# Even block with keys and queries projected first, Fourier tiles last, and a two-tile turn lag

### Which function is being tuned?

```python
def split(t):                                  # h @ w_in, or hc @ w_in
    f = t[..., :F]                             # F = 512
    q = _rms(t[..., F:F + QW].reshape(Bt, Lt, WIN_Q_HEADS, HEAD_DIM), q_g)
    k = _rms(t[..., F + QW:F + QW + KW].reshape(Bt, Lt, WIN_KV_HEADS, HEAD_DIM), k_g)
    v = t[..., F + QW + KW:].reshape(Bt, Lt, WIN_KV_HEADS, HEAD_DIM)
    return f, q, k, v
f, q, k, v = split(h @ w_in)
fc, qc, kc, vc = split(hc @ w_in)
q = _rope_2d(q, ang_row, ang_col)              # latent tokens alone
k = _rope_2d(k, ang_row, ang_col)
o = jnp.concatenate([_fourier_mix(f), _window_attention(q, k, v, kc, vc, sink)], axis=-1) @ w_out
oc = jnp.concatenate([_fourier_mix(fc), _ctx_attention(qc, kc, vc, sink)], axis=-1) @ w_out
```

### Which lines change?

The projection's tiles come in the order keys, queries, queries, Fourier, Fourier. In the even block a tile is turned when two more tiles' products are done instead of one; the last query tile is turned, and copied out, inside the Fourier stage (at its third step). VectorE's scaling, gain, rotation and copies of keys take both blocks of 128 tokens in one instruction where there were two, and the rotation's sine products take both halves in one. The constants from `na_mask` on (1,600 of the 2,880 KB) are loaded apart, ahead of the seventeenth tile of the first feed-forward stage, under a semaphore of their own.

```diff
+CONST_REST = CONST_AT["na_mask"][0]
...
-        qkv([("f", 0), ("f", 1), ("q", 0), ("q", 1), ("k", 0)], lambda o: ("ev_in", o),
+        qkv([("k", 0), ("q", 0), ("q", 1), ("f", 0), ("f", 1)], lambda o: ("ev_in", (4, 2, 3, 0, 1)[o]),
             (1, 1, 1, 1, 0) if ctx else (), which="ev", who=who)
...
+        def last_q_tile(ph):
+
+            before = plan[plan.index(ph) - 1]
+            j = max(j for j, (kind, *_) in enumerate(before["tiles"]) if kind == "q")
+            return ph["at"]["q"] - 1, (before["at"]["t"] + j) % RING
...
                 if t == 14:
-                    sp.dma_start(consts[:, CONST_HEAD:], consts_in[:, CONST_HEAD:]).then_inc(consts_loaded, 16)
+                    part = slice(CONST_HEAD, CONST_REST)
+                    sp.dma_start(consts[:, part], consts_in[:, part]).then_inc(consts_loaded, 16)
+                if t == first_ffn + 16:
+                    sp.dma_start(consts[:, CONST_REST:], consts_in[:, CONST_REST:]).then_inc(rest_loaded, 16)
...
             def qkv(ph):                                      # TensorE; ScalarE's is changed alike
...
-                waiting = columns = None
+                lag = 2 if ph["which"] == "ev" else 1
+                columns, waiting, done = None, [], 0
...
-                    if waiting is not None:
-                        turn(ph, *waiting)
-                        waiting = None
+                    done += 1
+                    if waiting and waiting[0][0] <= done - lag and (lag == 1 or done < 5):
+                        turn(ph, *waiting.pop(0)[1])
                     if kind in "qk":
-                        waiting = (q, staging[:, slot, :])
+                        waiting.append((done, (q, staging[:, slot, :])))
                         q += 1
...
             def fourier(ph):                                  # TensorE; ScalarE copies out there
                 f = ph["at"]["fo"]
                 pe.wait_ge(consts_loaded, 16)
                 pe.wait_ge(v_evac, RING + ph["at"]["ea"])
-                pe.wait_ge(q_staged, ph["at"]["q"])
                 pe.wait_ge(ada_evac, sum(k == "ada" for k, *_ in tiles[:ph["at"]["t"]]))
                 for g in range(5):
+                    if g == 2:
+                        last_q, slot = last_q_tile(ph)
+                        turn(ph, last_q, stage[:, slot, :])
...
+                        inv = head_inv[:].rearrange("p (b h o) -> p b h o", b=2, o=1).broadcast_to([P, 2, 4, HD])
+                        link(V.tensor_tensor(st.rearrange("p (b h) d -> p b h d", b=2), ps[:, bank:bank + 2, 0:T]
+                                             .rearrange("p b (h d) -> p b h d", d=HD), inv, ALU.mult))
                         ev_finish(ph, kind, slot, bank, who)
...
             def ev_finish(ph, kind, slot, bank, who):         # VectorE
...
+                ins = V.tensor_tensor(heads, heads, gain, ALU.mult)
                 if who == "lat":
+                    link(ins)
+                    cos = con("ev_cos").rearrange("p (b o d) -> p b o d", b=2, o=1).broadcast_to([P, 2, nh, HD])
+                    sin = con("ev_sin").rearrange("p (b o r x d) -> p b o r x d", b=2, o=1, r=2, x=2)
...
+                    link(V.tensor_tensor(ra, heads, cos, ALU.mult))
                     for b in range(2):
-                        link(V.tensor_tensor(ra, st4[:, b, 0:nh], cos, ALU.mult))
...
                         for y in range(2):
-                            for r in range(2):
-                                sn = sin[:, r:r + 1, y, :].broadcast_to([P, nh, 16])
-                                link(V.tensor_tensor(rb[:, :, r, y, :], x[:, :, r, 1 - y, :], sn, ALU.mult))
-                        ins = V.tensor_tensor(st4[:, b, 0:nh], ra,
-                                              rope_t[:, 1, 0:nh * HD].rearrange("p (h d) -> p h d", d=HD), ALU.add)
+                            sn = sin[:, b, :, :, y, :].broadcast_to([P, nh, 2, 16])
+                            link(V.tensor_tensor(xb[:, :, :, y, :], x[:, :, :, 1 - y, :], sn, ALU.mult))
+                    ins = V.tensor_tensor(heads, ra, rb, ALU.add)
                 if kind == "k":
-                    for b in range(2):
-                        link(V.tensor_copy(st4[:, b, 3], st4[:, b, 1]))
...
+                    link(ins)
+                    link(V.tensor_copy(st4[:, :, 3], st4[:, :, 1]))
+                    link(V.tensor_copy(st4[:, :, 2], st4[:, :, 1]))
+                    ins = V.tensor_copy(st4[:, :, 1], st4[:, :, 0])
                 ins.then_inc(q_staged, 1)
```

More of the change, by code:

```diff
@@ L397, in two_blocks_kernel @@
         consts_loaded = sem("consts_loaded")
+        rest_loaded = sem("rest_loaded")
         stored = sem("stored")
@@ L773, in qkv @@
                         columns = (m, bank + 1)
-                        if waiting is not None:
-                            turn(ph, *waiting)
-                            waiting = None
+                        if lag == 1 and waiting:
+                            turn(ph, *waiting.pop(0)[1])
                         continue
@@ L1201, in norm, with evac @@
                           scale=par("norm_w", ph["w"] * C + c)).then_inc(n_hi, 1)
+            def evac(ph, q, tile):
+                which, who = ph["which"], ph["who"]
+                act.wait_ge(q_turned, q + 1)
+                kind, g, *j = tile
+                for c in range(2):
+                    src = ps[:, pair(ph, 3) + q % 2, c * T:c * T + T]
+                    if which == "ev" and kind == "k":
+                        dst = (ev_k if who == "lat" else ev_kc)[:, c, :]
+                        ins = A(dst, src, ACT.Copy)
+                    elif which == "ev":
+                        ins = A(qT[:, 2 * g + c, :], src, ACT.Copy, scale=0.125)
+                    elif which == "od":
+                        dst = (qT if kind == "q" else kT if who == "lat" else kcT)[:, 2 * g + c, :]
+                        ins = A(dst, src, ACT.Copy, scale=od_q_gain[:] if kind == "q" else par("od_k_g"))
+                    else:
+                        ins = A((dq if kind == "q" else dk)[:, 4 * g + 2 * j[0] + c, :], src, ACT.Copy,
+                                scale=0.125 if kind == "q" else 1.0)
+                ins.then_inc(q_evac, 1)
             def qkv(ph):
@@ L1207, in qkv @@
                 normed = which != "dil"
[L1208 to L1226, removed]
+                lag = 2 if which == "ev" else 1
+                waiting, done = [], 0
                 for j, tile in enumerate(ph["tiles"]):
@@ L1233, in qkv @@
                         ada_row_of(at["t"] + j, bank)
-                        if waiting is not None:
-                            evac(*waiting)
-                            waiting = None
+                        if lag == 1 and waiting:
+                            evac(ph, *waiting.pop(0)[1])
                         continue
@@ L1260, in qkv @@
                         A(dv[:, g, :, jj * 256:jj * 256 + 256], both, ACT.Copy).then_inc(v_evac, 1)
-                    if waiting is not None:
-                        evac(*waiting)
-                        waiting = None
+                    done += 1
+                    if waiting and waiting[0][0] <= done - lag and (lag == 1 or done < 5):
+                        evac(ph, *waiting.pop(0)[1])
                     if kind in "qk":
-                        waiting = (q, tile)
+                        waiting.append((done, (q, tile)))
                         q += 1
-                if waiting is not None:
-                    evac(*waiting)
+                if lag == 1 and waiting:
+                    evac(ph, *waiting.pop(0)[1])
             def fourier(ph):
@@ L1272, in fourier @@
                 for g in range(5):
+                    if g == 2:
+                        evac(plan[plan.index(ph) - 1], last_q_tile(ph)[0], ("q", 1))
                     if g < 4:
@@ L1567, in qkv @@
                     inv = head_inv[:].rearrange("p (h o) -> p h o", o=1).broadcast_to([P, 8, HD])
-                    for b in range(2):
[L1569 to L1572, removed]
-                    if which == "od":
+                    if which == "od":
+                        for b in range(2):
+                            ins = V.tensor_tensor(st[:, 4 * b:4 * b + 4], ps[:, bank + b, 0:T].rearrange(
+                                "p (h d) -> p h d", d=HD), inv[:, 4 * b:4 * b + 4], ALU.mult)
+                            if b == 0:
+                                link(ins)
                         ins.then_inc(q_staged, 1)
                     else:
+                        inv = head_inv[:].rearrange("p (b h o) -> p b h o", b=2, o=1).broadcast_to([P, 2, 4, HD])
+                        link(V.tensor_tensor(st.rearrange("p (b h) d -> p b h d", b=2), ps[:, bank:bank + 2, 0:T]
+                                             .rearrange("p b (h d) -> p b h d", d=HD), inv, ALU.mult))
                         ev_finish(ph, kind, slot, bank, who)
@@ L1585, in ev_finish @@
```

(39 more changed lines are left out.)

### Where does the old version spend its time?

The page is one execution under the profiler, slowest core; times in us unless marked ns, Lnnn a source line. Parts: engine busy times, 40 slices in busy tenths (PEclk is TensorE's granted clock), DMA queues, the critical chain, the costliest instruction groups (busy, mean ns, idle before and its releaser), DMA issues.

```text
span 2858.5 us, 46060 instructions
## 1 busy us (share of the span) xinstructions
PE 2645.6 (93%) x19758; PEld 2416.8 (85%) x19758; DVE 1496.8 (52%) x2075; ACT 1301.3 (46%) x1793; POOL 443.0 (15%) x539
## 2 busy tenths in 40 slices
PE   6789997999999899999999868999999899999999
PEld 4579886898897799998898858979898798889897
DVE  2454455544555544835544975445545544835544
ACT  3443345433456543444533555444555533444533
POOL 0021110211105321304120001200000121304120
PEclk7889999999999999999999989999999999999999
DMA  7446643466448355434455404554243355435453
GB/s 294 162 175 252 242 162 108 188 235 237 147 149 113 103 196 205 172 125 171 162 190 199 148 10 157 196 176 177 104 145 122 111 192 200 173 121 184 162 192 140
DMA packets 67961, 478.82 MB, mean 168 GB/s; under 512 B 7920, under 2 KB 8112, under 8 KB 11440
## 3 DMA queue, kind: packets, MB, share of 16 engines
q1 hardware_dynamic: 63936, 464.85, 44.6%
q0 software_dynamic: 3824, 11.05, 2.7%
HBM read 474.79 MB, written 1.08 MB: 166 GB/s over the span
## 4 chain that ended last, share of the span: by engine, by line
PE 81%; DVE 8%; DMA 4%; ACT 3%; issue 2%; POOL 2%; SPq 0%; DVEq 0%; ACTq 0%; POOLq 0%
PE ps L953 19%; PE ps L621 12%; PE ps L622 12%; PE ps L623 12%; PE ps L651 5%; PE ps L653 5%; PE ps L652 5%; DVE cv L1794 3%; DMA bias_raw<-rel_bias_dram 2%; DMA w_raw<-weights_dram 2%; PE ps L869 1%; PE ps L891 1%; PE ps L699 1%; PE ps L661 1%; PE ps L855 1%
## 5 line engine op out<-in xcount | busy, mean ns | idle before, releaser
L1425 DVE TENSOR_TENSOR w_lo<-w_raw,w_hi 128x2048 fp32r<-128x2048 f32 x389 | 895.9, 2305 | 729.8 <-ACT w_hi L1098 729.2
L1098 ACT ACTIVATE w_hi<-w_raw 128x2048 fp32r<-128x2048 f32 x389 | 744.5, 1914 | 453.6 <-PE ps L953 340.8
L621 PE MATMUL ps<-H_hi,w_hi 128*128 128x256 f32 x3168 | 890.8, 281 | 18.0 <-POOL H_lo L1902 11.9
L622 PE MATMUL ps<-H_lo,w_hi 128*128 128x256 f32 x3168 | 883.6, 279 | 0.0
L623 PE MATMUL ps<-H_hi,w_lo 128*128 128x256 f32 x3168 | 883.3, 279 | 0.0
L621 PEld LDWEIGHTS ps<-H_hi,w_hi 128*128 128x128 f32 x3168 | 600.8, 190 | 32.7 <-issue 19.0
L623 PEld LDWEIGHTS ps<-H_hi,w_lo 128*128 128x128 f32 x3168 | 601.7, 190 | 0.0
L622 PEld LDWEIGHTS ps<-H_lo,w_hi 128*128 128x128 f32 x3168 | 600.4, 190 | 0.0
L651 PE MATMUL ps<-w_hi,H_hi 128*128 128x256 f32 x1248 | 355.4, 285 | 6.2 <-POOL H_lo L1902 4.1
L652 PE MATMUL ps<-w_lo,H_hi 128*128 128x256 f32 x1248 | 350.4, 281 | 0.0
L653 PE MATMUL ps<-w_hi,H_lo 128*128 128x256 f32 x1248 | 350.2, 281 | 0.0
(11 more groups left out here) (219 smaller groups left out, 2778.8 us busy)
## 6 DMA issues: line engine op xcount, KB each, us to landing
w_raw<-weights_dram SPq DMA_DIRECT2D x437, 1024.0 KB, 4.8
Y<-rows_in_dram POOLq DMA_DIRECT2D x9, 512.0 KB, 4.3
gate_row<-gate_rows POOLq DMA_DIRECT2D x6, 512.0 KB, 4.8
bias_raw<-rel_bias_dram POOLq DMA_DIRECT2D x32, 96.0 KB, 5.8
consts<-consts_in_dram SPq DMA_DIRECT2D x1, 2880.0 KB, 13.6
Y<-ctx_in_dram SPq DMA_DIRECT2D x1, 1024.0 KB, 10.3
X<-x_in_dram SPq DMA_DIRECT2D x1, 1024.0 KB, 8.2
out_dram<-X SPq DMA_DIRECT2D x2, 512.0 KB, 2.7
```

Of the source, the lines that this page charges most:

```text
L621: mm(out, whi[:, cols], hi, start=first, stop=False, skip_group_check=True)
L622: mm(out, whi[:, cols], lo, start=False, stop=False, skip_group_check=True)
L1098: return nc.scalar.activation(*a, **k)
L1425: V.tensor_tensor(w_lo[:, slot, :], w_raw[:, slot, :], whole(w_hi)[:, slot, :], ALU.subtract).then_inc(lo_done, 1)
```

### How fast was the old version?

| What | Value |
|---|---|
| median of three runs | 2862.26 us |
| the profiled execution, its own time | 2860.63 us |
| its span in the trace | 2858.5 us |
| mean granted TensorE clock | 0.965 |
| TensorE matmul busy | 2645.6 us (93%) |
| VectorE busy | 1496.8 us (52%) |
| ScalarE busy | 1301.3 us (46%) |
| GpSimd busy | 443.0 us (15%) |

### Did it help?

The edit saved 0.74% of the run time.

The changed kernel takes 2839.85 us (median of 6 runs, 2834.56 to 2847.07) against 2861.15 us before (6 runs, 2856.11 to 2865.9): 0.9926 of the time, 95% interval 0.9905 to 0.9947, so 21 us faster, between 15 and 27 by the interval. The profiled execution took 2844.8 us, its span is 2842.7 us.

What follows compares the result with a forecast made beforehand. TensorE was taken to set the pace in both projections, yet stand waiting for weights and VectorE. Savings of 27 us, less about 1 us for the second load and 1 to 2 for splits, gave 2836 us, between 2825 and 2847.

Steps and rivals of the forecast that it cites:

- The constants: Context's projection: weights queue behind the constants' load; cutting it from 2,880 to 1,280 KB saves 4.6 us.
- The transposes' waits: Both projections: TensorE's waits for VectorE at six transposes shrink, saving 10.8 (key tails), 5.6 (queries), 2.9 us (latent queries).
- The step that split the longest wait: Context's projection: wait until low halves are ready at 75.96 us is the load's; 3.1 us up to the transpose is saved.
- The clock: Fourier stages after both projections: granted clocks of 0.86 and 0.82 cost 4.6 us; with gaps gone, 3 us saved.
- The splits behind the chains: VectorE's splits of the last Fourier tiles stand behind key and query chains: 1 to 2 us lost in the latent stretch.
- the merged rotary: VectorE's merged rotary instructions shorten VectorE alone and pay only through the splits of the last Fourier tiles; no separate size.
- the feared loss of 30 us: Splits wait whole chains, 5 us at three tiles per token block, ending near 2866 us; slower by over 0.2%: chance 0.02.
- The second load: Feed-forward stage: the separate load of 1,600 KB of constants costs about 1 us felt.

### Why was the prediction right?

Forecast were 2836 us within 2825 to 2847, from a sum of 27 us saved and some 3 us lost, taken off the profiled execution's 2860.63 us. Measured were 2839.85 us, 21 us faster, and 2834.92 us in a second set, 0.9918 of the time before. Below, a "projection" lasts from its first product to the first Fourier matmul.

**The main cause.** TensorE no longer stands at the transposes of keys and queries, and the two projections went from 58.2 to 39.9 us and from 45.0 to 35.1 us. Before, TensorE waited 26.5 us in six transposes (12.3, 11.3 and 2.9) for VectorE's scaling, gain, rotation and copies; about 5.6 of them were the constants' load, for with that load split and nothing else changed 20.9 us were left. With the key tile first, the Fourier tiles last and two tiles between a tile and its turn, it waits at none of them in either projection. With the constants left in one load, the new order, the distance and the merged instructions took the context's projection from 58.2 to 46.6 us and the latent one from 45.0 to 36.3 us. The merged instructions are a small part of it: with VectorE's work per block again the projections took 41.3 and 37.0 us. The order alone is not enough: with turns one tile later, 10.8 us of waits came back at the transposes, and the projections took 48.1 and 38.9 us. Two tiles of distance in the old order were not tried.

**The constants: 4.6 us forecast.** Split alone, they shortened the context's projection by 5.7 us (one weight tile landed 6.25 us after its issue instead of 10.66), in the changed kernel by 6.7 us, about 1 of which is the clock of the first products. This is the right size, and the lesser cause: the split alone gave 0.9979 of the time, not told apart from 1.

**The transposes' waits: 10.8, 5.6 and 2.9 us forecast, 19.3 together.** Shown are 11.6 us in the context and 8.7 in the latent tokens with the constants left together, 20.3, with the clock inside the projections and the merged instructions in it. The step that split the longest wait (8.8 us) between the load and VectorE held: with the constants apart it was 3.0 us, near the 3.1 that the forecast left to VectorE. VectorE works in program order, and the query's chain stood behind the split of a tile whose weights had not landed.

**The clock: 3 us forecast.** The Fourier stages run at a granted clock of 1.00, at 0.86 and 0.82 before; by the first attention matmul they are 0.9 and 1.5 us shorter, 2.4 in all, with a transpose of 0.4 us added to each. Behind the gaps of 5 and 7 us that the key tile left, those stages began at the lower level (1.2 GHz; the granted clock from 103.5 to 106.5 and from 446 to 449 us is 0.54 and 0.50); with the gaps gone they stay at the upper (2.4 GHz). The Trainium skill, "TensorE: Matmul & The Clock Gate", section "What's actually happening", has the lower clock as the state that activity releases; the trace agrees, four transposes of the latent keys taking 1.11 us behind the gap and 0.60 us without it.

**The splits behind the chains: 1 to 2 us lost forecast, none measured.** In the latent projection TensorE waits for no low half of a Fourier tile, in either profiled execution of the change. The context's Fourier tiles wait 1.8 us for theirs, but these splits stand behind a load of weights: VectorE had been idle for 3.5 us ahead of each. With VectorE's work per block again, one split in the latent projection kept TensorE waiting for 1.6 us, and a transpose for 0.4. So the merged rotary does pay through the splits, as forecast, by some 2 us, and it is what kept this loss away; in the total it can't be measured. For the same reason the feared loss of 30 us, whole chains ahead of the splits, did not come.

**The second load: 1 us lost forecast, 1 to 3 measured.** In 65 us of the feed-forward stage around it TensorE is busy 63.2 us, in the same 65 us before 64.6 (windows of the changed kernel, then of the kernel before):

```profile
205.00:270.00 65.00, 63.22 (x577) 59.43 (x576) 27.47 (x25) 24.02 (x25) 10.85 (x19) 1.00 0.68 265
222.00:287.00 65.00, 64.60 (x590) 60.97 (x590) 27.82 (x25) 24.30 (x26) 12.12 (x21) 1.00 0.64 248
```

From the context's second normalisation to the latent one's first scaling, it is 217.3 us with the constants apart and 214.1 us with them together in the changed kernel. Put alone on the kernel before, the second load cost nothing there (214.9 against 215.2 us).

**What the forecast did not have.** The projections and Fourier stages give 30.6 us, more than the 27 summed. Some of it goes again at once: the code between the context's Fourier stage and the latent projection takes 4.2 us more than before (289.4 against 285.2), about half of it the second load's stretch above and half the context's attention, whose output product met the lower clock for longer (24 matmuls in 7.18 us, 5.73 before). Behind the latent attention, at 527 us of the kernel before, 29.5 us are left. That this is so near the 30.6 is luck: the latent attention happened to run 2.8 us faster, 64.1 us at a granted clock of 1.00 against 66.9 us at 0.95 before, where the second execution and the three variants of the changed kernel took 68.1 to 68.5 us. After that point the difference is the unchanged code's own scatter. Whether a few us are lost there by rule isn't settled by intervals of 0.5%; one of two profiled executions kept its whole lead, its span being 2829.5 us against 2858.5. So the terms were right in kind and roughly in size, and the close total owes something to errors that cancelled.

### What carries over to other kernels?

Put the tile with the longest chain on another engine first and the tile that needs only a copy last; then give each hand-back as many tiles of distance as the chain is long, and read the rest off the waits. A wait on an engine that works in program order may be that engine's wait for something else: look at what stands ahead in its order. A load that isn't needed yet costs what queues behind it; place it where transfers have slack, and look there for the price.

### What did the runs show of the hardware?

**A race between VectorE and GpSimd.** The latent projection of the changed kernel took 35.1 us in one execution and 31.1 in the other, with the same instructions. GpSimd's low halves of H and VectorE's weight split start there within a microsecond of each other. In the first execution GpSimd lost, as it did in the kernel before (its line first, then VectorE's two splits; start, busy, in us):

```profile
385.59 9.69 POOL L1914 TENSOR_TENSOR H_lo<-hn,H_hi 128x256 fp32r<-128x256 f32 x8 [48.51 <-ACT H_hi L1111]
389.12 5.58 DVE L1441 TENSOR_TENSOR w_lo<-w_raw,w_hi 128x2048 fp32r<-128x2048 f32 x2
```

In the second it won, and VectorE waited instead:

```profile
385.49 5.64 POOL L1914 TENSOR_TENSOR H_lo<-hn,H_hi 128x256 fp32r<-128x256 f32 x8 [48.54 <-ACT H_hi L1111]
389.08 6.41 DVE L1441 TENSOR_TENSOR w_lo<-w_raw,w_hi 128x2048 fp32r<-128x2048 f32 x2
```

Two of GpSimd's eight pieces took 2.78 us instead of 0.73 in the first; in the second one split took 4.21 us instead of 2.28. With the constants apart alone GpSimd won too, and that kernel's latent projection, unchanged, took 43.1 us instead of 45.0. TensorE waits for GpSimd's pieces, 4.7 us in the first and 1.4 us in the second. The Trainium skill, "SBUF — State Buffer", section "SBUF: two separate sides", has these two engines share one pair of ports under an exclusive lock that the loser waits out; both executions agree in that the loser's longer time has room for the other's instructions. That it is a port, no run here shows.

**A pace that differs at the same clock.** In two stretches of one execution of the changed kernel, both in feed-forward stages, with TensorE busy throughout and the granted clock at 1.00, 33 us held 294 matmuls in one and 282 in the other, all of one shape (128 x 256), 113 and 118 ns from one to the next:

```profile
1395.00:1428.00 33.00, 33.00 (x294) 33.00 (x293) 16.64 (x13) 13.15 (x12) 6.86 (x12) 1.00 0.52 192
2281.00:2314.00 33.00, 33.00 (x282) 33.00 (x282) 15.89 (x12) 12.31 (x11) 6.82 (x12) 1.00 0.52 188
```

The profile of the kernel before has it the other way round at the same places (283 and 294). This 4% holds for some hundred microseconds at a time and is not in the clock's record. It makes up much of the scatter: behind the latent attention 5,084 products of this shape kept the slower pace in the first profiled execution of the change and 3,018 in the second, by the traces some 9 of the 13.4 us between them. Its cause was not looked for.
